# Channel transforms in one block behind the tiles, mirrored copies shared in another order, a shifted first post-norm, and the last blocks' sums one output later

## The diff under test

- `FILL_AT` is gone. All eight channel transforms of the sample run in one block behind the last tile (`tiles_end`), in banks 0 to 3, followed by the transposes of tile 6. Then come the first two scores, the last modulation slices, the transposes of tile 7, and the 16 units without fillers.
- The plain copies are all on ScalarE, the mirrored ones of c = 0, 1 on VectorE (ahead of the heads of tile 15) and of c = 2, 3 on ScalarE, ahead of the first exponential.
- The prompt's values take banks 4 to 7 in turn instead of 4, 5, 7.
- The sample's Fourier projections stand in other places of tiles 4 to 7.
- In the first post-norm the second half of the sums comes one unit later, the root three units later, and the normalisations start three units later; the attention's own normalisation is written ahead of the post-norm's of the same unit.
- In blocks of 256 tokens the sums owed come after the second output instead of the first.

```diff
 SCALE_IN = (2, 3, 3, 3, 4, 4, 4, 5)
-F1_AT = {4: (0, 1), 5: (2, 3), 6: (4, 5), 7: (6, 7)}
+F1_AT = {4: ((), (0,)), 5: ((1,), (2,)), 6: ((3,), (4,)), 7: ((5,), (6, 7))}
 MIXED = (("tr", 1, 7), ("q16k", 1, 7), ("rt", 1, 7), ("nv", 6), ("nv", 7))
...
 ADA_AT.update({10 + i: 8 + i for i in range(6)})
-FILL_AT = {0: ("tr", 6), 2: ("ch", 0, 0), 3: ("ch", 0, 1), 5: ("ch", 1, 0), 6: ("ch", 1, 1), 8: ("ch", 2, 0),
-           9: ("ch", 2, 1), 11: ("ch", 3, 0), 12: ("ch", 3, 1), 14: ("tr", 7), 15: ("mod",)}
 UNITS = 96
...
-    def tr_bank(h, i):
-        return 6 if h == 1 and i >= 6 else 4 + i % 2
-
-    def prompt_bank(jb):
-        return (4, 5, 7)[jb % 3]
-
     def up_pair(c, part):
...
                 qkv_tile(h, i, ADA_AT.get(g))
-                for n in F1_AT.get(g, ())[0:1]:
+                for n in F1_AT.get(g, ((), ()))[0]:
                     f_tile(1, n, 7)
...
                     ins.then_inc(*C.inc("pe_done", "pr", l, h, which, b, d))
-                    mean_owed()
-                    squares_owed()
+                    if n > 256 or d > 0:
+                        mean_owed()
+                        squares_owed()
                     if d == 7:
...
                     turn_back(1, u // 12 - 1)
-                if u in (OUT_END + 5, OUT_END + 8):
+                if u in (OUT_END + 5, OUT_END + 9):
                     stats_half(0 if u == OUT_END + 5 else 1)
...
-            for u in range(17):
-                if u < 16:
-                    exponential(0, u)
-                kind, *which = FILL_AT.get(u - 1, (None,))
-                if kind == "ch" and which[1] == 0:
-                    c = which[0]
-                    act.wait_ge("bd", 1, c, 0)
-                    activate(hh[1][:, c, 0:512], bank(6), AF.Copy).then_inc(*C.inc("act_done", "fo", 1, c, 0))
-                if kind == "mod":
-                    act.wait_ge("ada", 0, 15)
-                    activate(mod[:, 0, 84:96], bank(6)[:, 0:12], AF.Copy).then_inc(*C.inc("act_done", "modlast"))
+            for c in range(4):
+                b = 2 * (c % 2)
+                act.wait_ge("bd", 1, c, 0)
+                activate(hh[1][:, c, 0:512], bank(b), AF.Copy).then_inc(*C.inc("act_done", "fo", 1, c, 0))
+                if c > 1:
+                    act.wait_ge("bd", 1, c, 1)
+                    activate(hh[1][:, c, 512:513], bank(b + 1)[:, 0:1], AF.Copy)
+                    activate(hh[1][:, c, 513:1024], bank(b + 1)[:, 511:0:-1], AF.Copy).then_inc(
+                        *C.inc("act_done", "fo", 1, c, 1))
+            exponential(0, 0)
+            act.wait_ge("ada", 0, 15)
+            activate(mod[:, 0, 84:96], bank(6)[:, 0:12], AF.Copy).then_inc(*C.inc("act_done", "modlast"))
+            for u in range(1, 16):
+                exponential(0, u)
...
                 exponential(1, u)
-                if u == OUT_END + 10:
+                if u == OUT_END + 13:
                     root_first()
...
                     put_back(0, jb - 1)
-                kind, *which = FILL_AT.get(jb - 1, (None,))
-                if kind == "tr":
-                    move_transposed(1, *which)
-                if kind == "ch" and which[1] == 1:
-                    c = which[0]
-                    dve.wait_ge("bd", 1, c, 1)
-                    cp(hh[1][:, c, 512:513], bank(6)[:, 0:1])
-                    cp(hh[1][:, c, 513:1024], bank(6)[:, 511:0:-1]).then_inc(*C.inc("dve_done", "fo", 1, c, 1))
             put_back(0, 15)
...
                     put_back(1, u // 12 - 1)
+                if u % 12 == 11:
+                    normalise(1, u // 12)
                 for d in range(8):
...
                     total_sums(0, 0, "mix", 0, 0, T)
-                if u in (OUT_END + 6, OUT_END + 9):
+                if u in (OUT_END + 6, OUT_END + 10):
                     variance_half(0 if u == OUT_END + 6 else 1)
-                at = u - OUT_END - 11
+                at = u - OUT_END - 14
                 if at >= 0 and at % 3 == 0 and at // 3 < 8:
                     normalise_first(at // 3)
-                if u % 12 == 11:
-                    normalise(1, u // 12)
             put_back(1, 7)
...
```

More of the change, by code:

```diff
@@ L446, in transposes @@
         def transposes(h, i):
-            b = tr_bank(h, i)
+            b = 4 + i % 2
             claim([b], ("kT", h, i))
@@ L532, in qkv_pass @@
                     transposes((g - 2) // 8, (g - 2) % 8)
-                for n in F1_AT.get(g, ())[1:]:
+                for n in F1_AT.get(g, ((), ()))[1]:
                     f_tile(1, n, 7)
@@ L682, in values_prompt @@
                         keys = pT[u % 4][:, a * 512 + n * nq + t * 128:a * 512 + n * nq + (t + 1) * 128]
-                        ins = mm(bank(prompt_bank(u))[:, 65 * (2 * a + t):65 * (2 * a + t) + 65], keys,
+                        ins = mm(bank(4 + u % 4)[:, 65 * (2 * a + t):65 * (2 * a + t) + 65], keys,
                                  va[0][:, kt, j // 2, 0:65], start=n == 0 and a == 0 and t == 0, stop=n == 1,
@@ L708, in turn_back @@
             nt = jobs_of(h)[jb][2] // 128
-            ot = bank(prompt_bank(jb) if h == 0 else value_bank(jb)).bitcast(BF16)
+            ot = bank(4 + jb % 4 if h == 0 else value_bank(jb)).bitcast(BF16)
             for t in range(nt):
@@ L712, in turn_back, with tiles_end, last_slices @@
             ins.then_inc(*C.inc("pe_done", "ot", h, jb))
-        def fill(kind, *which):
-            if kind == "tr":
[L716 to L722, removed]
+        def tiles_end():
+            for c in range(4):
+                dft_channels(1, c, 0, 2 * (c % 2))
+                dft_channels(1, c, 1, 2 * (c % 2) + 1)
+            transposes(1, 6)
+        def last_slices():
+            claim([6], ("modlast",))
+            for s in (14, 15):
+                ada_mms(0, s, bank(6)[:, 6 * s - 84:6 * s - 78], s == 14)
         def attention_prompt():
+            tiles_end()
             scores(0, 0, 0)
             scores(0, 1, 1)
+            last_slices()
+            transposes(1, 7)
             for u in range(16):
-                claim([prompt_bank(u)], ("attn", 0, u))
+                claim([4 + u % 4], ("attn", 0, u))
                 if u + 2 < 16:
@@ L733, in attention_prompt @@
                     turn_back(0, u - 1)
-                if u in FILL_AT:
-                    fill(*FILL_AT[u])
             turn_back(0, 15)
@@ L1232, in move_transposed @@
         def move_transposed(h, i):
-            ptr = bank(tr_bank(h, i)).bitcast(BF16)[:, 0:768].rearrange("p (m n) -> p m n", n=128)
+            ptr = bank(4 + i % 2).bitcast(BF16)[:, 0:768].rearrange("p (m n) -> p m n", n=128)
             dve.wait_ge("tr", h, i)
@@ L1316, in qkv_pass @@
                     dve.e.memset(va[1][:, :, :, 64:65], 1.0).then_inc(*C.inc("dve_done", "vones", 1))
+            for c in range(2):
+                dve.wait_ge("bd", 1, c, 1)
+                b = bank(2 * c + 1)
+                cp(hh[1][:, c, 512:513], b[:, 0:1])
+                cp(hh[1][:, c, 513:1024], b[:, 511:0:-1]).then_inc(*C.inc("dve_done", "fo", 1, c, 1))
             heads(15)
+            move_transposed(1, 6)
+            move_transposed(1, 7)
         def normalise(h, jb):
@@ L1323, in normalise @@
                 dve.wait_ge("o", 0, jb)
-                o4 = bank(prompt_bank(jb))[:, 0:260].rearrange("p (a t n) -> p a t n", a=2, n=65)
+                o4 = bank(4 + jb % 4)[:, 0:260].rearrange("p (a t n) -> p a t n", a=2, n=65)
             else:
@@ L1345, in put_back @@
             j, q0, nq, _ = jobs_of(h)[jb]
-            b = prompt_bank(jb) if h == 0 else value_bank(jb)
+            b = 4 + jb % 4 if h == 0 else value_bank(jb)
             dve.wait_ge("ot", h, jb)
```

## The computation

```python
h = x * (1 + scale) + shift                          # adaLN, per half
f, q, k, v = split(h @ w_in)                         # 512 | 512 | 128 | 128
fourier = real(fft2(f by 8 groups of 64, axes=(token, channel), norm='ortho'))
q, k = rms_norm(q), rms_norm(k)                      # the sample also gets axial rope
attn = softmax(q @ k.T / 8) @ v                      # sample: 1,024 own + 512 cached keys
x = LN(alpha * x + gate * (concat(fourier, attn) @ w_out))   # the first post-norm
x = LN(alpha * x + gate * conv_ffn(x * (1 + scale2) + shift2))
# layer 1: the same with  (bg * conv3(cg * xin)) @ w_out  in place of the mixer
```

## The kernel as it stood

| | |
|---|---|
| time, median of 3 runs | 1526.58 us (1526.19 to 1533.77) |
| the profiled execution's own time | 1525.2 us |
| its span, slowest core / fastest | 1523.6 / 1518.8 us |
| mean granted TensorE clock by core | 0.974 to 0.978 of full |
| PE busy | 1425.9 us (94%), x8322 |
| DVE busy | 1057.3 us (69%), x1127 |
| ACT busy | 655.4 us (43%), x730 |
| POOL busy | 487.2 us (32%), x385 |
| exponentials on ACT (128x1024) | x112, mean 1116 ns |

### Profiler output for the unedited kernel

How to read it: one execution, slowest core, us unless ns; L and a number is a source line. 1 busy time by engine, 2 the same in 40 slices (tenths; PEclk the granted TensorE clock), 3 DMA queues, 4 the chain that set the end, 5 groups by cost and what they waited for, 6 DMA issues and landing times.

```text
span 1523.6 us, 22245 instructions; the slowest of 8 cores (1518.8 to 1523.6 us)
## 1 busy us (share of the span) xinstructions
PE 1425.9 (94%) x8322; PEld 683.5 (45%) x8322; DVE 1057.3 (69%) x1127; ACT 655.4 (43%) x730; POOL 487.2 (32%) x385
## 2 busy tenths in 40 slices
PE   1789789889999999999999999999999999999996
PEld 0345444444444444444444444444444444444465
DVE  0267744588777697999524977977998525999557
ACT  0344578774444333555312423424555313444324
POOL 1135403203444432444331004005344332354322
PEclk9999889889999999999999999999999999999998
DMA  9967637976444533444544335334444533579202
GB/s 192 241 141 114 100 57 127 145 147 125 83 71 83 100 66 56 82 71 77 103 78 73 71 63 98 62 57 77 75 79 79 96 66 65 109 136 187 45 29 83
DMA packets 39769, 145.03 MB, mean 95 GB/s; under 512 B 5360, under 2 KB 9968, under 8 KB 39408
## 3 DMA queue, kind: packets, MB, share of 16 engines
q0 software_dynamic: 29584, 122.57, 47.2%
q1 hardware_dynamic: 10080, 21.05, 4.6%
HBM read 252.52 MB, written 9.44 MB: 172 GB/s over the span
## 4 chain that ended last, share of the span: by engine, by line
PE 85%; DVE 6%; DMA 4%; ACT 3%; issue 2%; POOL 0%; DVEq 0%; ACTq 0%; POOLq 0%
PE psall L404 84%; DMA slot<-w_ada 3%; DVE convr L1120 2%; DVE x L1120 1%; ACT convr L862 1%; DMA slot<-w_qkv 1%; ACT x L862 1%; DVE convr L1243 0%; DVE h L1126 0%; DVE x L1123 0%; DVE h L1129 0%; PE psall L711 0%; ACT rstd L862 0%; DVE x L1129 0%; ACT actr L862 0%
## 5 line engine op out<-in xcount | busy, mean ns | idle before, releaser
L404 PE MATMUL psall<-h,slot 128*128 128x512 bf16 x3840 | 843.5, 380 | 0.4 <-issue 0.4
L404 PEld LDWEIGHTS psall<-h,slot 128*128 128x128 bf16 x3840 | 372.0, 98 | 441.7 <-issue 3.8
L1123 DVE SCALAR_TENSOR_TENSOR convr<-psall,vec,convr 128x1023 f32<-128x1023 f32 (+1 forms) x352 | 447.2, 1280 | 70.0 <-ACT convr L862 51.1
L862 ACT ACTIVATE convr<-psall,vec 128x1024 f32<-128x1024 f32 x176 | 196.0, 1114 | 295.4 <-POOL actr L1675 152.3
L404 PE MATMUL psall<-actr,slot 128*128 128x512 bf16 (+1 forms) x1378 | 294.5, 376 | 2.4 <-DVE x L1123 2.4
L1123 DVE SCALAR_TENSOR_TENSOR x<-psall,dv,x 128x1024 f32<-128x1024 f32 (+2 forms) x88 | 86.9, 991 | 207.9 <-PE psall L404 207.8
L1675 POOL TENSOR_TENSOR actr<-convr 128x1024 bf16<-128x1024 f32 x88 | 208.4, 2368 | 26.5 <-ACT convr L862 23.0
L404 PEld LDWEIGHTS psall<-actr,slot 128*128 128x128 bf16 x1378 | 134.7, 98 | 160.8 <-issue 3.4
L862 ACT ACTIVATE convr<-x 128x1024 f32<-128x1024 f32 (+2 forms) x72 | 62.2, 866 | 265.2 <-DVE x L1123 256.7
L1657 POOL DMA_DIRECT2D slot<-w_up x88 | 51.3, 583 | 384.2 <-PE psall L404 373.9
L1120 DVE TENSOR_TENSOR x<-x,rstd 128x1024 f32<-128x1024 f32 (+2 forms) x160 | 168.0, 1068 | 3.0 <-ACT rstd L862 0.5
(11 more groups left out here) (84 smaller groups left out, 749.2 us busy)
## 6 DMA issues: line engine op xcount, KB each, us to landing
slot<-w_up POOLq DMA_DIRECT2D x88, 512.0 KB, 5.6
slot<-w_ada POOLq DMA_DIRECT2D x32, 768.0 KB, 10.6
slot<-w_down POOLq DMA_DIRECT2D x25, 704.0 KB, 7.2
slot<-w_conv POOLq DMA_DIRECT2D x16, 768.0 KB, 7.5
x<-xT SPq DMA_DIRECT2D x16, 512.0 KB, 13.8
slot<-w_out POOLq DMA_DIRECT2D x16, 512.0 KB, 5.6
yT<-x SPq DMA_DIRECT2D x8, 512.0 KB, 5.7
x<-w_down POOLq DMA_DIRECT2D x5, 704.0 KB, 14.4
```

The costliest lines, as they stand in the source:

```text
L404: return pe.e.matmul(*a, **k)
L862: return act.e.activation(out=out, in_=in_, func=func, scale=scale, bias=bias)
L1123: return dve.e.scalar_tensor_tensor(out=out, in0=in0, scalar=scalar, in1=in1, op0=op0, op1=op1)
```

## On the chip

Change in run time: -0.6%.

| | before | after |
|---|---|---|
| median, 7 runs each, one chip | 1526.66 us | 1518.16 us |
| ratio after / before | | 0.994, 95% interval 0.9925 to 0.9955 |
| the profiled execution's own time | 1525.2 us | 1518.47 us |
| spans of the 8 cores, mean | 1521.1 us | 1513.2 us |
| TensorE / VectorE / ScalarE busy | 1425.9 / 1057.3 / 655.4 us | 1428.8 / 1056.4 / 656.5 us |

The kernel is 8.5 us faster by the medians, 0.6%. No engine has less work; what went is waiting and time at the lower clock. Some executions lie 50 us and more above the rest, before and after alike; the ratios leave them out.

What follows compares the result with a forecast made beforehand. Three things bound the kernel where the change acts: the prompt's attention ring, TensorE's wait in the tiles, and the last blocks' wait; post-norm counted zero. 5 + 1.5 + 0.3, about 6.8 us off 1526.6, gave 1519.8 us, range 1514 to 1526.

Steps and rivals of the forecast that it cites:

- the prompt's attention: Stretch from 165.7 to 203.8 us: without fillers, the sample's scores start near 198.5 instead of 203.8, 5 us less.
- the last blocks: Before 1492.07 us: wait and slow output move one output back, VectorE passes on the first block's later sums, 0.3 us less.
- the tiles: Before 90.37 us: the DFT and transposes fill about half of TensorE's wait for the modulated input, 1.5 us less.
- the first post-norm: Around 298.41 us: ScalarE's idle time goes to three exponentials, but the root ends about 1 us later; counted as zero.
- the case of over 0.5%: Whole kernel: faster by over 0.5%, chance 0.42; within 0.5% had 0.54 and slower 0.04.
- a ring: Prompt's attention: TensorE walks with ScalarE and VectorE; fillers cost matmuls plus a short wait, without them units take about 1.1 us.
- the forecast's own 19 us: Prompt's attention: sixteen units, a few at the half clock, take about 19 us after first values near 178 us.
- The way to the other side: Prompt's attention: block held until 183 us, units at half clock 1.6 us each, ending at 1529 us; slower had chance 0.04.
- late normalisations at 2 us: Part of the strongest way to the other side: VectorE's late normalisations add 2 us.
- TensorE's 3.17 us wait for the modulated input: In the tiles before 90.37 us: the DFT and transposes were to fill about half, 1.5 us less.
- the root's wait of 3.32 us: First post-norm: ScalarE's idle time ahead of 298.41 us goes to three exponentials; the root then ends about 1 us later.
- the 2.61 us wait: Last blocks, before 1492.07 us: with the slow 4.23 us output behind it, it moves one output back.

Runs made afterwards that it cites:

- the block alone: The kernel after with the Fourier tiles' places, first post-norm and last blocks' sums as before: 1524.52 us, 0.9958 of the kernel before.

## Afterwards

### Why the prediction came close, and where its terms were off

The forecast was 6.8 us off, 1519.8 us; measured were 8.5 us and 1518.16 us. The main cause is the one it named: channel transforms, transposes and slices no longer stand between the units of the prompt's attention. With that part of the change alone the kernel took 0.9958 of the time before, 6.4 us less, and the stretch from the sample's first DFT to its first scores fell from 81.8 to 75.6 us (75.5 with the whole change). The number came close in part by luck, since errors cancelled: the prompt's attention was put 1.3 us and the last blocks 1.5 us too low, the tiles 1.6 us too high, and the first post-norm, put at nothing, lost about 1 us behind the attention, which a gain without a shown cause covered in this trace. The time lies in the stated range, but the gain, 0.6%, fell to the case of over 0.5%, which had been given 0.42 beside 0.54 for within 0.5%.

**The prompt's attention: 5 us forecast, 6.3 measured.** The step was that the 16 units turn in a ring over TensorE, ScalarE and VectorE, in which every filler costs its matmuls and a wait, and that without fillers a unit takes about 1.1 us. The trace shows it. From the first values to the sample's scores it took 32.8 us before and 17.1 after, while TensorE's busy time over the whole stretch stayed (24.9 and 24.1 us) and its time outside work fell from 13.2 to 8.4 us. That the block waits for VectorE's mirrored copies and the first values come near 178 us was forecast as well: 178.4 us as the mean of the cores, behind a wait of 3.81 us. With these copies on ScalarE the first values came at 175.9. The term was small by 1.3 us because of the stretch behind the first values: it was put at 20.5 us, although the forecast's own 19 us for the 16 units end at 197 and not at 198.5, and it took 17.1. The forecast left open which of the moved pieces counts: with the transforms alone moved the stretch was 78.1 us, 3.7 of the 6.3; the transposes brought 2.3, and the last modulation slices, put back behind the units alone, 0.3, which is about as much as traces of the same code differ. How much of the 3.7 us is the ring and how much the one bank that all eight transforms shared isn't separated. The trace before shows both: the transform at 189.15 us waited 0.59 us until VectorE had emptied the bank, and scores behind the next transform waited 0.41 us for an exponential. VectorE and TensorE, core 0:

```profile
188.26 0.75 DVE L1129 CAST h<-psall 128x1 bf16<-128x1 f32 x2
...
190.59 0.60 PE L404 MATMUL psall<-actr,cbfs 128*128 128x511 bf16 x3
191.60 0.39 PE L404 MATMUL psall<-actr 64*128 64x256 bf16 x4 [0.41 <-ACT x L862]
```

The way to the other side, TensorE at the lower clock through all units at 1.6 us each, didn't come: the block ended at 175.10 and not at 183, and two units that ran at the lower clock at 180 us took 1.4 and 1.3 us (core 3). (Its own terms, 183 and 16 times 1.6, add up to more than its 1529 us.) Its other part, late normalisations at 2 us, came at about half.

**The tiles: 1.5 us forecast, none measured.** This step failed. It took TensorE's 3.17 us wait for the modulated input as time that the DFT and the transposes of tile 4 could fill. The DFT did fill it, but those transposes wait for VectorE too: its copy of the keys ends just ahead of its modulations in the same queue. VectorE after, core 3:

```profile
87.02 1.17 DVE L1129 CAST convr<-actr 128x256 bf16<-128x256 f32 x1
88.11 0.80 DVE L1126 TENSOR_SCALAR h<-x,dv,mod 128x1024 bf16<-128x1024 f32 x1
88.83 1.52 DVE L1126 TENSOR_SCALAR h<-rstd,dv,mod 128x1024 bf16<-128x1024 f32 x2
```

The copy is done at 88.2 us, TensorE's transposes wait 2.66 us for it, and the last two Fourier tiles, now one behind the other in one bank, wait 0.84 us for ScalarE's copy. The sample's first DFT starts at 120.0 us, before at 119.9 us.

**The first post-norm: nothing forecast, about 1 us lost.** The forecast saw that the root's wait of 3.32 us goes and that VectorE's later normalisations then run to the attention's end, and put the balance at zero. For the attention itself that holds: from the sample's first scores to the attention's last transpose it took 132.1 us with the old order and 131.8 to 132.2 us with the new one on the same chip. But the attention's last normalisation now stands behind the post-norm's in VectorE's queue, and TensorE waits longer for it. The end of the attention on core 0, before, then after:

```profile
333.67 0.17 DVE L1129 COPY mod<-psall 128x6 f32<-128x6 f32 x1 [1.24 <-PE psall L404]
334.88 0.38 PE L711 MATMUL psall<-cbfs,convr 128*128 128x128 bf16 x4 [1.32 <-DVE convr L1120]
```

```profile
320.75 2.55 DVE L1120 TENSOR_TENSOR x<-x,rstd 128x1024 f32<-128x1024 f32 x2
323.40 0.81 DVE L1126 TENSOR_SCALAR h<-x,dv 128x1024 bf16<-128x1024 f32 x1
324.13 0.15 DVE L1129 COPY mod<-psall 128x6 f32<-128x6 f32 x1
325.35 0.59 PE L704 MATMUL psall<-cbfs,convr 128*128 128x128 bf16 x4 [2.53 <-DVE convr L1120]
```

The wait is 1.32 or 1.33 us on all 16 cores of the two traces with the old order; in the six with the new one it is 1.32 to 3.58 us, 2.1 to 2.9 us as the mean of a trace's cores. Behind it TensorE stays at the lower clock for 3.8 to 4.6 us in place of 1.3 and 2.6 (means again). The stretch from there to the first output of 256 tokens, whose code is the same in all kernels, took 1132.4 to 1132.8 us with the new order and 1131.1 and 1131.8 with the old one, without what a granted clock of 0.81 cost in some traces. The 130.5 us that the profiled kernel after took for the attention is not explained by the order, since five further traces with the new order don't show it.

**The last blocks: 0.3 us forecast, 1.8 measured.** The mis-sized term. The forecast had the 2.61 us wait and the slow output behind it move one output back. VectorE does hand on the later sums of the first block, as it said: with those sums put back alone, the time from the first output of 256 tokens to the end was 52.3 us in place of 54.6. But the wait and the slow output didn't come back in one piece. Before, on core 0, TensorE waited 2.61 us at once, and its granted clock then fell; after, it waits three times, 0.25, 0.73 and 0.99 us, and keeps the full clock. So the later sums of the middle block are worth 4.1 us (52.3 beside 56.4 us before), about the wait with the slow output, and those of the first block take 2.3 us back. The columns are as above, before, then after:

```profile
1492.00:1494.00 2.00, 1.87 (x11) 1.37 (x12) 1.72 (x5) 0.42 (x1) 0.00 (x0) 0.72 0.03 9
1494.00:1496.50 2.50, 2.50 (x15) 1.80 (x14) 1.12 (x4) 0.93 (x2) 0.00 (x0) 0.54 0.00 0
```

```profile
1489.00:1491.00 2.00, 1.66 (x14) 1.38 (x15) 1.72 (x6) 0.42 (x1) 0.00 (x0) 1.00 0.12 46
1491.00:1493.50 2.50, 2.50 (x25) 2.24 (x24) 2.40 (x8) 1.34 (x3) 0.13 (x1) 1.00 0.00 0
```

In 2.5 us TensorE ran 15 matmuls before and 25 after. From its start to the next output's, the slow output took 4.07 us on this core and 3.59 to 4.07 us on the eight, 3.85 us as their mean; at 1.00 an output takes 2.40 us. That is 1.45 us of the 1.8; the rest is less waiting. One core bears this out: with the sums put back and the wait of 2.60 us there, but the clock at 1.00, it took 54.9 us, 1.5 less than the mean before and 0.3 more than the kernel after. The Trainium skill, "TensorE: Matmul & The Clock Gate", Part 1, puts the start-to-start time of a matmul at its columns over 1.2 GHz at the lower level and over 2.4 GHz, plus 2.5 ns, at the upper. For 22 matmuls of 256 columns that makes 4.7 and 2.4 us, an estimate by that page; the trace agrees at the upper level (2.40 us) and is below at the lower (4.07 us), as the clock was at 0.50 only from 1492.9 to 1496.3 of the 1492.5 to 1496.6 us that the output took.

**The sum.** As means over the cores, 6.3 us from the prompt's attention, 1.3 from the sample's, and 1.8 from the last blocks, less 0.1 in the tiles and 1.4 between the attention's last transpose and the last blocks, make the 7.9 us by which the mean span fell; the slowest core's time fell by 8.5. The 1.4 us goes with the clock: TensorE was at the lower level there for 4.2 us in place of 1.3. That the sample's attention gave 1.3 us in this trace has no cause shown here.

### What to carry to other kernels

Work that has no hurry is no free filler in a ring of short dependent steps over three engines: eight transforms of 0.6 to 1.1 us each, through one bank, cost 3.7 us more between the units than in one block in front, though that block itself waited 5.4 us. Ahead of moving work into a wait, look at what the moved work waits for; if it is the same engine's queue, as VectorE's at 88 us, the wait only changes its name. And price a wait of TensorE with what stands behind it: 2.6 us of waiting cost another 1.2 to 1.7 us at the lower clock, on 15 of 16 cores. Work moved off one wait can also lengthen the next: the normalisations that let the root start at once made TensorE wait 0.8 to 1.6 us longer ahead of the attention's last transposes.

### What the runs showed of the hardware

- TensorE's clock behind a wait: in the kernel before and in that with the block alone, TensorE waited 2.60 to 2.67 us in the last blocks after a long stretch at a granted clock of 1.00. On 15 of these 16 cores the clock fell around the end of the wait to 0.50, its lower level of 1.2 GHz, and the next output took 3.75 to 4.23 us; on one, behind 2.60 us, it stayed at 1.00 and the output took 2.56 us. Behind waits of 0.25, 0.73 and 0.99 us it stayed at 1.00 on all 8 cores of the kernel after. So the length of the wait alone doesn't settle it.
- Within one execution the cores reach the sample's first scores up to 4 us apart (199.8 to 203.8 us before), with the same program and no data shared.
- The long stretch from the attention's last transpose to the end took 1184.9 to 1192.1 us as the mean of the cores in eight traces, although only its last 57 us were changed, by at most 4.1 us. The rest is the granted clock. Up to the first output of 256 tokens, where the code is the same, five cores of the kernel before ran at 1.00 throughout and took 1130.5 us each; two cores of the kernel with the block alone took 1137.5 us, with 3.4 us at 0.50 and 30.2 us at 0.81. Fitted over all 64 cores, an estimate, a microsecond at 0.50 costs 0.49 us and one at 0.81 costs 0.18 us, and no core lies more than 0.04 us off. So a term of 1 or 2 us can't be read from whole times here before the clock is taken out. It can be read from short stages: the last blocks agree within 0.1 us on the eight cores of most traces, the prompt's attention within 0.4 to 2 us, and its means of three traces with the same code within 0.3 us.
